# Experts' weights in a decoder trunk: one set of loads for each row block, or one for two blocks of an expert

**Profile.** One profiled execution on the slowest core, in us unless ns is written; L12 is line 12 of the kernel. 1 busy time (PEld: TensorE's weight loads), 2 busy tenths in 40 slices (PEclk: granted clock), 3 DMA queues, 4 the chain that ended last, 5 costly groups with the idle time before them and its releaser, 6 DMA issues. The chain is left out here.

```text
span 2642.6 us, 38861 instructions
## 1 busy us (share of the span) xinstructions
PE 2387.9 (90%) x13209; PEld 1816.9 (69%) x13209; DVE 1520.2 (58%) x2389; ACT 1134.2 (43%) x1696; POOL 228.2 (9%) x248
## 2 busy tenths in 40 slices
PE   7998999999979999969997899389999999999928
PEld 3446999996358888834655544378988898898813
DVE  6653555554344442231017772388998999899832
ACT  7301222222024442101003671178888888888810
POOL 0002333340000000010000000200000000000020
PEclk9999999999789999979998899589999999999959
DMA  3110000002012222222232000299999999999741
GB/s 148 64 64 0 1 0 0 0 0 119 0 64 95 95 97 95 79 95 97 87 106 78 1 1 0 79 367 352 365 352 352 351 368 338 361 360 363 280 151 64
DMA packets 97886, 389.20 MB, mean 147 GB/s; under 512 B 11489, under 2 KB 12001, under 8 KB 93665
## 3 DMA queue, kind: packets, MB, share of 16 engines
q1 hardware_dynamic: 91904, 367.95, 38.0%
q0 software_dynamic: 5920, 20.46, 2.1%
HBM read 374.20 MB, written 12.07 MB: 146 GB/s over the span
## 5 line engine op out<-in xcount | busy, mean ns | idle before, releaser
L2011 DVE TENSOR_TENSOR moe_lo<-moe_raw,moe_hi 128x1024 fp32r<-128x1024 f32 x506 | 605.6, 1222 | 85.9 <-ACT moe_hi L1965 83.6
L1965 ACT ACTIVATE moe_hi<-moe_raw 128x1024 fp32r<-128x1024 f32 x506 | 532.6, 1059 | 126.4 <-PE bank L1956 64.6
L1938 PE MATMUL bank<-moe_hi,moe_gh 128*128 128x256 f32 x1320 | 377.0, 286 | 24.2 <-DVE moe_h L2020 16.1
L1939 PE MATMUL bank<-moe_lo,moe_gh 128*128 128x256 f32 x1320 | 372.4, 282 | 0.0
L1940 PE MATMUL bank<-moe_hi,moe_gl 128*128 128x256 f32 x1320 | 372.0, 282 | 0.0
L1938 PEld LDWEIGHTS bank<-moe_hi,moe_gh 128*128 128x128 f32 x1320 | 250.2, 190 | 30.9 <-DVE moe_h L2020 21.9
L1939 PEld LDWEIGHTS bank<-moe_lo,moe_gh 128*128 128x128 f32 x1320 | 250.3, 190 | 0.6
L1940 PEld LDWEIGHTS bank<-moe_hi,moe_gl 128*128 128x128 f32 x1320 | 250.3, 190 | 0.0
L1000 DVE TENSOR_TENSOR ffn_lo<-ffn_raw,ffn_hi 128x1024 fp32r<-128x1024 f32 x66 | 80.9, 1226 | 206.7 <-ACT ffn_hi L971 206.7
L461 PE MATMUL bank<-slot_a 128*128 128x128 f32 (+1 forms) x1216 | 161.6, 278 | 0.0
L971 ACT ACTIVATE ffn_hi<-ffn_raw 128x1024 fp32r<-128x1024 f32 x66 | 70.0, 1061 | 194.2 <-PE bank L947 104.6
(11 more groups left out here) (326 smaller groups left out, 4113.9 us busy)
## 6 DMA issues: line engine op xcount, KB each, us to landing
moe_raw<-in_m_up SPq DMA_DIRECT2D x341, 512.0 KB, 5.9
moe_raw<-in_m_down SPq DMA_DIRECT2D x165, 512.0 KB, 6.4
ffn_raw<-in_w_up SPq DMA_DIRECT2D x44, 512.0 KB, 3.5
slot_a<-in_w_rkv SPq DMA_DIRECT2D x6, 2048.0 KB, 8.0
ffn_raw<-in_w_down SPq DMA_DIRECT2D x22, 512.0 KB, 3.4
rows_y<-moe_y POOLq DMA_DIRECT2D x15, 512.0 KB, 6.9
slot_b<-in_w_kv SPq DMA_DIRECT2D x6, 1024.0 KB, 4.8
slot_a<-in_w_o_a SPq DMA_DIRECT2D x2, 2048.0 KB, 10.8
```

The costliest lines, as they stand in the source:

```text
L1938: pe.matmul(out, gh[:, cols], wh[:, w], start=first, stop=False)
L1939: pe.matmul(out, gh[:, cols], wl[:, w], start=False, stop=False)
L1965: act.activation(hi[u % RING][:, :], raw[u % RING][:, :], ACT.Copy).then_inc(s["hi"], 1)
L2011: dve.tensor_tensor(lo[u % RING][:, :], raw[u % RING][:, :], f32(hi[u % RING][:, :]), ALU.subtract).then_inc(s["lo"], 1)
```

**Old kernel.**

| what | value |
|---|---|
| time, median of 3 | 2645.04 us (2644.57 to 2650.64) |
| profiled execution, own time | 2644.26 us |
| profiled execution, span | 2642.6 us |
| granted TensorE clock, mean | 0.954 of full speed |
| busy: PE, DVE, ACT | 2387.9, 1520.2, 1134.2 us |
| weight slabs split by the experts phase (15 x 33 + 11) | 506 |
| one split on VectorE, on ScalarE | 1222 ns, 1059 ns |
| first and last ScalarE split of the experts phase, start | 1713.0 and 2507.8 us |

**Reference program.**

```python
logits = (xt @ w_router).astype(jnp.float32) + b_router
top_logit, top_e = lax.top_k(logits, TOP_K)            # 2 of 8
weights = jax.nn.softmax(top_logit, axis=-1)
...
def expert_block(args):
    xb, e = args
    gt, up = jnp.split(xb @ w_gu[e], 2, axis=-1)       # 1024 -> 2 x 1408
    return (jax.nn.silu(gt) * up) @ w_down[e]          # 1408 -> 1024
ys = lax.map(expert_block, (xs, block_e)).reshape(n_rows, D)
y_assign = ys[dest] * w_sorted[:, None].astype(ys.dtype)
out = jax.ops.segment_sum(y_assign, tok_sorted, num_segments=n_tok)
```

**Patch.** There are now 11 "loads" in straight-line code in place of the loop over 15 blocks. The first four serve two blocks of one expert each (8 blocks), the other seven serve one block. The routing puts an expert's first 256 or 512 rows into such a pair while there are pairs left. In a double load TensorE uses each slab for both blocks before it goes on. The ring of high and low parts has 8 slabs in place of 11, the ring of raw slabs 10. The row buffer, y, the gathered rows' parts, h and its parts are there twice. All transposes take turns on banks 6 and 7, and banks 2 to 5 hold the output of two blocks.

```diff
-    be = at(2624, 16)
+    be = at(2624, 12)
+    twos, dend, dst = (at(2640 + 16 * i, NE) for i in range(3))
...
-            link(dve.tensor_tensor_scan(bend, k.c("ones")[:, 0:NE], nblk, 0.0, ALU.mult, ALU.add))
+            link(dve.tensor_scalar(twos, nblk, 2.0, None, ALU.is_ge))
+            link(dve.scalar_tensor_tensor(out=twos, in0=nblk, scalar=4.0, in1=twos, op0=ALU.is_ge, op1=ALU.add))
+            link(dve.tensor_tensor_scan(dend, ones8, twos, 0.0, ALU.mult, ALU.add))
+            link(dve.tensor_tensor(dst, dend, twos, ALU.subtract))
...
+            link(dve.tensor_tensor(t, ranks, wide(twos), ALU.is_lt))
+            link(dve.tensor_tensor(t, t, wide(dst), ALU.mult))
+            link(dve.tensor_tensor(dest, ranks, wide(nblk), ALU.add))
+            link(dve.tensor_tensor(dest, dest, t, ALU.add))
+            link(dve.tensor_scalar(t, dest, float(NBLK * P), float(-(N_TWICE + 5) * P), ALU.is_ge, ALU.mult))
+            link(dve.tensor_tensor(dest, dest, t, ALU.add))
...
+LOADS = [("D", i) for i in range(4)] + [("S", i) for i in range(7)]
+N_TWICE = 4
...
-    RING = n_f
+    RAW, RING = 10, 8
...
+    blocks = [(2 * i, 2 * i + 1) if kind == "D" else (2 * N_TWICE + i,) for kind, i in LOADS]
+    L = len(LOADS)
+    turn_order = [("rows", 0, j, i) for j in range(len(blocks[0])) for i in range(2)]
+    for p in range(L):
+        js = range(len(blocks[p]))
+        turn_order += [("h", p, j, i) for i in (0, 1) for j in js]
+        if p + 1 < L:
+            turn_order += [("rows", p + 1, j, i) for j in range(len(blocks[p + 1])) for i in range(2)]
+        turn_order += [("h", p, j, 2) for j in js]
+    turn_bank = {key: 6 + n % 2 for n, key in enumerate(turn_order)}
...
+            def bank_free(key):
+                if key in turn_before:
+                    old = turn_before[key]
+                    if old[0] == "rows":
+                        pe.wait_ge(s["gl"], rows_at[old])
+                    else:
+                        pe.wait_ge(s["tl"], turn_at[old])
...
-            with each_block(pe) as b:
-                pe.wait_ge(s["gl"], 2 * b + 2 + A)
...
-                turn(b, 1)
-                turn_rows(b + 1)
-                turn(b, 2)
...
+            for p in range(L):
+                js = range(len(blocks[p]))
+                for j in js:
+                    pe.wait_ge(s["gl"], rows_at["rows", p, j, 1])
+                for x in range(n_f):
+                    for j in js:
+                        up(p, x, j, j == len(js) - 1)
+                    if 2 * x + 2 == T0:
+                        turn(p, 0)
+                turn(p, 1)
+                if p + 1 < L:
+                    turn_rows(p + 1)
+                turn(p, 2)
...
+                    if u == n_up + RING:
+                        turned(p, 1)
+                        if p + 1 < L:
+                            gathered(p + 1)
+                        turned(p, 2)
+                    split(p, u)
```

More of the change, by code:

```diff
@@ L1790, in _ @@
                                               op1=ALU.add))
[L1791 to L1795 removed]
+            ones8 = k.c("ones")[:, 0:NE]
@@ new lines, in _ @@
+            link(dve.scalar_tensor_tensor(out=nblk, in0=twos, scalar=-2.0, in1=nblk, op0=ALU.mult, op1=ALU.add))
+            link(dve.tensor_tensor_scan(bend, ones8, nblk, 0.0, ALU.mult, ALU.add))
+            link(dve.tensor_tensor(nblk, bend, nblk, ALU.subtract))
+            link(dve.scalar_tensor_tensor(out=nblk, in0=twos, scalar=-2.0, in1=nblk, op0=ALU.mult, op1=ALU.add))
+            dve.tensor_scalar(twos, twos, float(2 * P), None, ALU.mult)
+            link(dve.tensor_scalar(nblk, nblk, float(2 * N_TWICE), float(P), ALU.add, ALU.mult))
@@ L1800, in _ @@
             dve.engine_nop().then_inc(indexed, 1)
[L1802 to L1805, removed]
+            past = at(2048, 96).rearrange("p (q e) -> p q e", q=12)
+            for many, first, last_ones in ((N_TWICE, 0, dend), (8, N_TWICE, bend)):
+                numbers = k.c("iota")[:, 0:many].rearrange("p (b e) -> p b e", e=1).to_broadcast([P, many, NE])
+                ends = last_ones.rearrange("p (b e) -> p b e", b=1).to_broadcast([P, many, NE])
+                op = dve.tensor_tensor(past[:, first:first + many, :], ends, numbers, ALU.is_le)
+            link(op)
             link(dve.tensor_reduce(be, past, AX.X, ALU.add))
             link(dve.tensor_scalar(be, be, float(NE - 1), None, ALU.min))
-            link(dve.tensor_copy(k.block_expert[:, :], be))
+            link(dve.tensor_copy(k.block_expert[:, 0:12], be))
+LOADS = [("D", i) for i in range(4)] + [("S", i) for i in range(7)]
+N_TWICE = 4
 def phase_experts(k):
@@ L1820, in phase_experts @@
     n_f = D_FFE // P
+    n_up = 2 * n_f
     U = 3 * n_f
-    RING = n_f
-    A = RING + 1
+    RAW, RING = 10, 8
     s = {n: k.sem("moe_" + n) for n in (
[L1825 to L1828, removed]
+        "picked", "rows_turned", "gh", "gl", "hi", "lo", "used", "part_used", "sig", "part", "h", "turn", "th", "tl", "y")}
@@ L1829, in phase_experts @@
+    raw_in = [k.sem(f"moe_raw{i}") for i in range(RAW)]
+    stored, rows_in = ([k.sem(f"moe_{n}{i}") for i in range(2)] for n in ("stored", "rows_in"))
+    slots_in = k.sem("moe_slots_in")
     scope = ExitStack()
     hold = lambda name, n, dt=F32: scope.enter_context(nc.sbuf_tensor("moe_" + name, [P, n], dt))
+    two = lambda name, n, dt=F32: [hold(f"{name}{i}", n, dt) for i in range(2)]
     f32 = lambda ap: ap.bitcast(F32)
-    raw = [hold(f"raw{i}", D) for i in range(RING)]
+    raw = [hold(f"raw{i}", D) for i in range(RAW)]
@@ L1833, in phase_experts @@
     hi, lo = ([hold(f"{p}{i}", D, F32R) for i in range(RING)] for p in ("hi", "lo"))
[L1834 to L1842, removed]
+    picked, rows, y = two("picked", 1, I32), two("rows", D), two("y", D)
@@ new lines, in phase_experts @@
+    gh, gl = two("gh", KT * P, F32R), two("gl", KT * P, F32R)
+    h, sg = two("h", D_FFE), two("sg", P)
+    th, tl = two("th", D_FFE, F32R), two("tl", D_FFE, F32R)
+    blocks = [(2 * i, 2 * i + 1) if kind == "D" else (2 * N_TWICE + i,) for kind, i in LOADS]
+    order = [(p, j) for p, mine in enumerate(blocks) for j in range(len(mine))]
+    nth = {each: n for n, each in enumerate(order)}
+    L = len(LOADS)
+    T0, T1 = 14, n_up
+    hidden_order = [(p, x, j) for p in range(L) for x in range(n_f) for j in range(len(blocks[p]))]
@@ new lines, in phase_experts, with share, up_bank @@
+    turn_before = dict(zip(turn_order[2:], turn_order))
+    rows_at = {key: n + 1 for n, key in enumerate(each for each in turn_order if each[0] == "rows")}
+    turn_at = {key: n + 1 for n, key in enumerate(each for each in turn_order if each[0] == "h")}
+    def share(i):
+        return min(4, n_f - 4 * i)
+    def up_bank(p, x, j):
+        return k.bank[j if len(blocks[p]) == 2 else x % 2]
+    up_before, holder = {}, {}
+    for each in hidden_order:
+        side = each[2] if len(blocks[each[0]]) == 2 else each[1] % 2
+        up_before[each] = holder.get(side)
+        holder[side] = each
@@ L1844, in phase_experts @@
+    part_at = {key: n + 1 for n, key in enumerate((p, x) for p in range(L) if len(blocks[p]) == 2 for x in range(n_f))}
     with nc.Block() as block:
@@ L1846, in _ @@
         def _(sp):
[L1847 to L1870, removed]
@@ L1871, in _ @@
-            for each in raw_in:
-                sp.wait_ge(each, 16 * (U // RING * NBLK + 1))
+            for p in range(L):
+                e = sp.value_load(k.block_expert[0:1, p:p + 1], min_val=0, max_val=NE - 1)
+                for u in range(U):
+                    g = U * p + u
+                    if g == 4:
+                        sp.wait_ge(k.scattered, 16 * 2 * MT)
+                    if g >= RAW:
+                        sp.wait_ge(s["lo"], g - RAW + 1)
+                    if u < n_up:
+                        src = io["m_up"][ds(e * n_f + u // 2, 1), :, u % 2 * D:(u % 2 + 1) * D]
+                    else:
+                        src = io["m_down"][ds(e * n_f + u - n_up, 1)]
+                    sp.dma_start(raw[g % RAW][:, :], src.rearrange("a p c -> (a p) c")).then_inc(raw_in[g % RAW], 16)
@@ L1874, in _, with gather @@
         @block.gpsimd
         def _(pool):
[L1876 to L1884, removed]
+            def gather(p):
+                for j, b in enumerate(blocks[p]):
+                    n = nth[p, j]
+                    if n >= 2:
+                        q, i = order[n - 2]
+                        pool.wait_ge(s["rows_turned"], rows_at["rows", q, i, 1])
+                        pool.wait_ge(rows_in[n % 2], 16 * (n // 2))
+                    pool.nop(nofuse=True)
+                    pool.tensor_copy(picked[n % 2][:, :], k.slot_token[:, b:b + 1]).then_inc(s["picked"], 1)
+                    pool.wait_ge(s["picked"], n + 1)
+                    pool.nop(nofuse=True)
+                    pool.indirect_dma_start(rows[n % 2][:, :], None, io["tokens"],
```

(202 more changed lines are left out.)

66 lines of the change are left out of this document (27 added, 39 removed).

**After the run.** New time over old: 1.0021, so close to no change.

The changed kernel takes 2653.82 us (median of 18, 2646.73 to 2662.77), the kernel before 2647.39 us (median of 18, 2644.57 to 2651.12). The ratio is 1.0021, 95% interval 1.0014 to 1.0029: slower by 0.2%, where 2640 us had been forecast and a small gain.

A forecast was written before the change was run, and what follows sets the result against it. TensorE was taken to set the pace in the experts phase, so fewer loads could give at most about 33 us. The terms -17 + 15 - 2 + 3 - 3 - 2 made about -6 us: 2640 us, range 2618 to 2662 us.

The forecast's parts named there:

- both effects: Experts phase: straight-line code was to take 17 us away, transposes through two banks to give 15 us back.
- TensorE sets the pace, so fewer loads can't give more than its waits: Experts phase, 1707 to about 2510 us: TensorE's records stand back to back but for about 2.2 us of waits a block.
- The bound of 33 us: Experts phase: the most that fewer loads can give, from about 2.2 us of TensorE waits a block.
- Straight-line code takes 17 us of waits away: At each block's start: no reload of ScalarE's table needed, so the wait goes, 15 x 1.15 = 17 us.
- The two banks give 15 us back: Between up and down projection: transposes wait for two banks, 6 x 2.2 + 3 x 0.6 = 15 us more.
- 5.3 had been worked out: Single load: down projection about 5.3 us after the up projection, where it took 3.1 us before.
- 6.8 had been worked out: Double load: down projection after about 6.8 us, where two blocks took 6.2 us before.
- Start, routing and end: First splits fewer: 3 us less; some 16 more routing operations: 3 us more; no unused splits at end: 2 us less.
- The way to slower: Two-bank chain 2 us more a load, long code fetched late beside full DMA queues: 20 to 25 us, 2662 us; slower 0.25.

**Why the prediction was wrong.**

The main cause of the outcome: turning rows and hidden layer through two banks of PSUM in place of four cost 41.3 us (2653.82 us for the changed kernel, 2612.49 us with more banks and all else kept), and that ate the 33.4 us that the straight-line code had brought (the kernel before takes 2613.72 us with its loops written out and nothing else changed, 2647.16 us as it was). About half of the 41.3 us is waiting and half is a lower clock of TensorE. What was left of the change, the double loads with their routing, shorter rings and doubled buffers, is the distance between 2613.72 and 2612.49 us: -33.4 - 1.2 + 41.3 is +6.7 us; measured were +6.4 us. The forecast had both effects with the right signs but too small, at about half (-17 us) and not much over a third (+15 us).

**TensorE sets the pace, so fewer loads can't give more than its waits.** Right, and the part to keep. A quarter fewer loads (363 splits in place of 506) took 158 us from VectorE and 75.5 MB from the reads of memory, and with enough banks the double loads brought nothing (2612.49 us with them, 2607.36 us with 15 single loads). The bound of 33 us was meant for all that could be gained, though, and 15 single loads with four banks came out 40 us faster than before. It left out that the same matmuls could take less of TensorE's own time: busy time was 2387.9 us before and 2372.3 us there.

**Straight-line code takes 17 us of waits away.** The first step that failed, by its size: 33.4 us. The wait that it named, at each block's start, was priced rightly: 16.1 us in the phase, and none with the loops written out. The trace of before has two table loads ahead of each such wait, not one, 30 of 1.28 us in all; with the loops written out one is left. What the sum had not is the rest: the wait at the end of the up projection fell too, from 16.2 to 11.4 us, though the forecast had kept it, and 7.5 us came off TensorE's busy time, and 1.7 us off the wait behind the phase. Why these fell is not shown; the table loads are the likely cause of the first wait alone. The Trainium skill, "ScalarE activation tables: per-element evaluation and per-set limits", section "Table sets in the compiler and the runtime", says that the back end places the table loads for each block of code on its own. The traces agree: a loop body has two loads in each of its 15 passes, the straight-line code one in all.

**The two banks give 15 us back.** The second step that failed, and the larger: 41.3 us. The waits themselves were foreseen in kind. At a single load the row transposes waited 2.9 to 3.4 us for VectorE, and at one of them the down projection began 5.2 us after the up projection's end (2287.77 to 2293.01 us), where 5.3 had been worked out. (Before it was 2.9 us, 2023.78 to 2026.66 us, and not the 3.1 us of the forecast.) At the first and the third double load it began after 9.7 us (1796.30 to 1805.96 us) and 9.8 us (2005.80 to 2015.58 us), where 6.8 had been worked out. Two things were missing there. The chain was longer: ScalarE and VectorE could not work it off at their own rate, as had been assumed, because with two banks a transpose, its copy and its subtraction follow each other, with gaps of about 1 us on VectorE between pairs. With the waits filled and the clock at full speed it still took 8.6 us at the third double load. And the clock was taken to stay at full speed.

**The clock.** No term of the sum had it, and it was half of the loss. Behind a wait of 2.6 us with short bursts of transposes around it the granted clock fell to 0.50, the lower level of 1.2 GHz, for about 10 us. Eight row transposes took 1.94 us there, and 1.25 us at the same place with the clock kept up. Filling the waits with matmuls that compute nothing, with the chain of banks left as it was, kept the clock at 1.00 and took 23.2 us off (2653.82 to 2630.62 us). With more banks the waits shrank by 20.5 us and TensorE's busy time by 19.8 us, which gives nearly the same split. The Trainium skill, "TensorE: Matmul & The Clock Gate", section "Loop structure matters more than you think", has waits between matmuls as what makes the engine run cold. This case agrees, with waits of 2.6 to 3.4 us that VectorE ended and not DMA.

**Start, routing and end: -3, +3 and -2 us.** The longer routing took 3.1 us more, as forecast (from the count of the blocks to the slots 5.4 us in place of 2.3). The start brought only 0.8 us of its 3, so that the first up matmul came 2.3 us later after the count of the blocks, where nothing had been forecast. The wait of TensorE behind the phase fell from 40.9 to 38.2 us, 2.7 us less where 2 had been forecast for the end.

**The way to slower.** A chain 2 us a load longer and late fetch of long code were to make 2662 us. The first half is what happened at the first and the third double load, with 3 us each. The second didn't: the loop's code written out for 15 blocks, with DMA as full as before, was the faster form by 33 us. The time of 2653.82 us lay inside the range of 2618 to 2662 us by luck, because one effect was too small by 16 us and the other by 26 us, with opposite signs; the direction was wrong.

Open: what took 7.5 us off TensorE's busy time when the loops were written out, and why the wait at the end of the up projection fell with it.

**What to carry to other kernels.**

When one engine sets the pace and is nearly full, sharing loads or work among the others can give back little more than its waits for them; here it gave nothing. Look instead at what holds it up where its work changes kind. Giving up buffers or PSUM banks at such a point to make the shared form fit can cost more than the sharing brings, and a wait of TensorE there can be paid a second time in clock: here the clock doubled the price. Check the granted clock in 10 us windows behind each such wait. A loop of the hardware can have costs of its own that don't look like the loop, such as the two table loads in each pass here; count them from the trace for the whole body before you price a change that removes it, and measure that part alone.

**What the runs showed of the hardware.**

Short waits were enough for the granted clock to fall. At the third double load of the changed kernel TensorE's longest idle stretch was 2.59 us, with transposes and waits of 0.6 us in turn behind it, and the clock was 0.50 in the 10 us that followed. In the changed kernel with more banks, whose waits at the double loads are 1.6 us at most, it fell too, but less: to 0.86 in a window of 10 us at two changes from a double load and to 0.91 at another. In the kernel before, whose waits are 1.2 us at most, it stood at 1.00.

Matmuls of 256 columns follow each other at two rates at the full clock. In the kernel before, and also in it with its loops written out, they start 118 ns apart. In the kernels with the doubled buffers and the rings of 8 and 10 slabs, parts of the up projection run at 113 ns, for instance in the 15-load kernel with four banks (timeline of PE at 2035.73 us; then the kernel before at 2015.73 us):

```profile
2035.73 0.28 PE L2002 MATMUL bank<-moe_hi,moe_gl 128*128 128x256 f32 x1
...
2036.41 0.28 PE L2002 MATMUL bank<-moe_hi,moe_gl 128*128 128x256 f32 x1
```

```profile
2015.73 0.28 PE L1939 MATMUL bank<-moe_lo,moe_gh 128*128 128x256 f32 x1
...
2016.44 0.28 PE L1939 MATMUL bank<-moe_lo,moe_gh 128*128 128x256 f32 x1
```

Six matmuls take 0.68 us in the first and 0.71 us in the second. The granted clock is 1.00 in both. What makes the difference was not tried. It could be part of why 15 single loads with four banks were 6 us faster than the kernel before with its loops written out, but that is argued and not shown.
